# Expert loop of a mixture-of-experts layer: gate and up product in three fp32r parts, and their weights laid down in one run per partition

## The edit

Rows and gate and up weights are each split into a rounded fp32r part (`_hi`, written by ScalarE) and the rest (`_lo`, the difference, written by VectorE), and each float32 matmul becomes three fp32r matmuls: hi by hi, hi by lo, lo by hi. ScalarE now takes both halves of the rows and both halves of 4,096 weight elements per partition; VectorE subtracts the same pieces. The rest of the weights has the place of the raw weights, so refills still wait for `hidden`. VectorE makes the weights' rest for tile n+2 ahead of the gating of tile n+1. Gate and up weights lie apart in the buffer, so that a load writes 8 KB in one run per partition in place of eight runs of 1 KB. `mm_parts` was there already:

```diff
--- before.py
+++ after.py
@@ -168,6 +168,10 @@
         y_e = [work(D) for _ in range(2)]
         assert at[0] <= 9 * D
         lng2, lnb2 = reg_lat[:, 0:D], reg_lat[:, D:2 * D]
+        xgT_hi = [parts_at(f"xgT_hi{i}", "reg_work", (2 + i) * D, [P, KD, P]) for i in range(2)]
+        xgT_lo = [parts_at(f"xgT_lo{i}", "reg_klo", i * D, [P, KD, P]) for i in range(2)]
+        wgu_hi = [parts_at(f"wgu_hi{i}", "reg_x", i * KD * 2 * FF, [P, 2, KD, FF]) for i in range(2)]
+        wgu_lo = [parts_at(f"wgu_lo{i}", r, 0, [P, 2, KD, FF]) for i, r in enumerate(("reg_mod", "reg_up"))]
 
         te_cmp = reg_lat[:, 2 * D:2 * D + E]
         place = reg_lat[:, 4 * D:4 * D + T * E].rearrange("p (t e) -> p t e", e=E)
@@ -177,8 +181,8 @@
         hot_dv = reg_x[:, 2 * D:2 * D + TOPK * T * 2 * TILES_MAX].rearrange("p (a n j) -> p a n j", n=TOPK * T, a=2)
         over = reg_x[:, 7 * D + TOPK * T * E:7 * D + 3 * T * E].rearrange("p (e t) -> p e t", t=T)
 
-        wgu = [reg_mod[:, 0:KD * 2 * FF].rearrange("p (k n) -> p k n", k=KD),
-               reg_up[:, 0:KD * 2 * FF].rearrange("p (k n) -> p k n", k=KD)]
+        wgu = [reg_mod[:, 0:KD * 2 * FF].rearrange("p (g k n) -> p g k n", g=2, k=KD),
+               reg_up[:, 0:KD * 2 * FF].rearrange("p (g k n) -> p g k n", g=2, k=KD)]
         wdn = [reg_mod[:, KD * 2 * FF:KD * 2 * FF + 2 * D].rearrange("p (k n) -> p k n", k=2),
                reg_up[:, KD * 2 * FF:KD * 2 * FF + 2 * D].rearrange("p (k n) -> p k n", k=2)]
 
@@ -350,6 +354,8 @@
         table_done = sem("table_done")
         ld_gu = [sem(f"ld_gu{i}") for i in range(2)]
         ld_dn = [sem(f"ld_dn{i}") for i in range(2)]
+        gu_hi = sem("gu_hi")
+        gu_lo = sem("gu_lo")
         idx_set = sem("idx_set")
         gathered = [sem(f"gathered{i}") for i in range(2)]
         xgT_done = sem("xgT_done")
@@ -462,8 +468,8 @@
                 return sp.value_load(te_i[0:1, bass.ds(j, 1)], min_val=0, max_val=E - 1)
 
             def load_gate_up(e, b):
-                for w, at0 in ((w_gate, 0), (w_up, FF)):
-                    sp.dma_start(wgu[b][:, :, at0:at0 + FF],
+                for g, w in enumerate((w_gate, w_up)):
+                    sp.dma_start(wgu[b][:, g],
                                  w[0, bass.ds(e, 1)].rearrange("o (p k) n -> p (o k) n", p=P)).then_inc(ld_gu[b], 16)
 
             def load_down(e, b):
@@ -802,7 +808,6 @@
 
                 pe.wait_ge(gathered[b], i * 16 + 16)
                 if not (isinstance(i, int) and i == 0 and b == 0):
-                    pe.wait_ge(xgT_outA, i * 2 + b)
                     pe.wait_ge(xgT_outV, i * 2 + b)
                 rows = xg[b].rearrange("p (q k) -> p k q", k=KD)
                 for half in range(2):
@@ -812,11 +817,12 @@
 
             def hidden(i, b):
 
-                pe.wait_ge(ld_gu[b], i * 32 + 32)
-                pe.wait_ge(xgT_outA, i * 2 + (b + 1))
                 pe.wait_ge(xgT_outV, i * 2 + (b + 1))
                 for k in range(KD):
-                    ins = mm(PS[:, 2 + b, :], xgT[b][:, k, :], wgu[b][:, k, :], k == 0, k == KD - 1)
+                    if k % 4 == 0:
+                        pe.wait_ge(gu_lo, i * 4 + (2 * b + k // 4 + 1))
+                    ins = mm_parts(PS[:, 2 + b, :].rearrange("p (g n) -> p g n", g=2), xgT_hi[b][:, k, :], xgT_lo[b][:, k, :],
+                                   wgu_hi[b][:, :, k, :], wgu_lo[b][:, :, k, :], k == 0, k == KD - 1)
                 ins.then_inc(hid_done, 1)
 
             def turn_hidden(i, b):
@@ -1008,17 +1014,32 @@
 
             def rows_out(i, b):
                 act.wait_ge(xgT_done, i * 2 + (b + 1))
-                nc.scalar.activation(xgT[b][:, 0:4, :], PS[:, 0, :].rearrange("p (k q) -> p k q", k=4), ACT.Copy).then_inc(xgT_outA, 1)
+                for half in range(2):
+                    nc.scalar.activation(xgT_hi[b][:, half * 4:half * 4 + 4, :],
+                                         PS[:, half, :].rearrange("p (k q) -> p k q", k=4), ACT.Copy).then_inc(xgT_outA, 1)
+
+            def round_gu(i, b):
+
+                act.wait_ge(ld_gu[b], i * 32 + 32)
+                if not isinstance(i, int):
+                    act.wait_ge(hid_done, i * 2 + (b - 1))
+                for half in range(2):
+                    ks = slice(half * 4, half * 4 + 4)
+                    nc.scalar.activation(wgu_hi[b][:, :, ks, :], wgu[b][:, :, ks, :], ACT.Copy).then_inc(gu_hi, 1)
 
             def silu(i, b):
                 act.wait_ge(hid_done, i * 2 + (b + 1))
                 nc.scalar.activation(sil[b], PS[:, 2 + b, 0:FF], ACT.Silu).then_inc(silu_done, 1)
 
+            act.wait_ge(w_acc, 1)
+            round_gu(0, 0)
             rows_out(0, 0)
+            round_gu(0, 1)
             silu(0, 0)
             rows_out(0, 1)
             with act.Fori(0, rounds) as i:
                 for b in range(2):
+                    round_gu(i + 1, b)
                     silu(i + b, 1 - b)
                     rows_out(i + 1, b)
             silu(rounds, 1)
@@ -1372,8 +1393,20 @@
             rounds = dve.value_load(rounds_i[0:1, 0:1], min_val=T - 1, max_val=TILES_MAX // 2 - 1)
 
             def rows_out(i, b):
-                dve.wait_ge(xgT_done, i * 2 + (b + 1))
-                dve_.tensor_copy(xgT[b][:, 4:8, :], PS[:, 1, :].rearrange("p (k q) -> p k q", k=4)).then_inc(xgT_outV, 1)
+                for half in range(2):
+                    ks = slice(half * 4, half * 4 + 4)
+                    dve.wait_ge(xgT_outA, i * 4 + (2 * b + half + 1))
+                    ins = dve_.tensor_tensor(xgT_lo[b][:, ks, :], PS[:, half, :].rearrange("p (k q) -> p k q", k=4),
+                                             xgT_hi[b][:, ks, :].bitcast(F32), ALU.subtract)
+                ins.then_inc(xgT_outV, 1)
+
+            def rest_gu(i, b):
+
+                for half in range(2):
+                    ks = slice(half * 4, half * 4 + 4)
+                    dve.wait_ge(gu_hi, i * 4 + (2 * b + half + 1))
+                    dve_.tensor_tensor(wgu_lo[b][:, :, ks, :], wgu[b][:, :, ks, :], wgu_hi[b][:, :, ks, :].bitcast(F32),
+                                       ALU.subtract).then_inc(gu_lo, 1)
 
             def gated(i, b):
                 dve.wait_ge(silu_done, i * 2 + (b + 1))
@@ -1391,12 +1424,15 @@
                                           scalar=slot_w[:, bass.ds(i * 2 + b, 1)], in1=g2p, op0=ALU.mult, op1=ALU.mult).then_inc(ye_out, 1)
 
             dve.sem_inc(ye_out, 1)
+            rest_gu(0, 0)
             rows_out(0, 0)
+            rest_gu(0, 1)
             gated(0, 0)
             rows_out(0, 1)
             with dve.Fori(0, rounds) as i:
                 for b in range(2):
                     hidden_out(i, b)
+                    rest_gu(i + 1, b)
                     gated(i + b, 1 - b)
                     rows_out(i + 1, b)
                     result_out(i, b)
```

## What the kernel has to compute

```python
# t = h.reshape(N, D): N = 1024, D = 1024, 32 experts, EXPERT_FF = 256
for e in range(N_EXPERTS):
    he = jax.nn.silu(t @ w_gate[e]) * (t @ w_up[e])
    out = out + gates[:, e:e + 1] * (he @ w_down[e]).astype(jnp.float32)
```

## Baseline

| | before |
|---|---|
| median of 3 runs | 1230.78 us (1230.17 to 1232.31) |
| profiled execution, its span | 1227.6 us |
| busy: PE, VectorE, ScalarE, GpSimd | 1131.0, 607.3, 292.8, 237.5 us |
| 860 to 940 us (inside the expert loop): PE, VectorE, ScalarE busy | 80.00, 19.13, 6.87 us of 80 |
| same stretch: granted TensorE clock, DMA share | 1.00, 0.91 |
| 860 to 1020 us: DMA | 313 GB/s; gate and up weights move in packets of 1 KB |
| 5 to 25 us (loads with runs of 8 KB): DMA | 381 GB/s |

### One profiled run, no edit

One profiled execution on the slowest core, in us unless ns is written; L12 is line 12 of the kernel. 1 busy time (PEld: TensorE's weight loads), 2 busy tenths in 40 slices (PEclk: granted clock), 3 DMA queues, 4 the chain that ended last, 5 costly groups with the idle time before them and its releaser, 6 DMA issues.

```text
span 1227.6 us, 17502 instructions
## 1 busy us (share of the span) xinstructions
PE 1131.0 (92%) x5806; PEld 813.1 (66%) x5806; DVE 607.3 (49%) x1190; ACT 292.8 (24%) x653; POOL 237.5 (19%) x270
## 2 busy tenths in 40 slices
PE   0999799999999999999999958999999999999962
PEld 0656699999999999997888846454455454545421
DVE  7296456666666565566477772222222222222238
ACT  0432533334333333334221110000000000000102
POOL 1000211111111111114233321112212211211227
PEclk9999899999999999999999965999999999999997
DMA  9977100000000000001112106888988999998755
GB/s 344 333 285 271 48 8 8 6 6 7 6 6 6 13 6 6 6 0 34 36 69 70 69 35 229 282 305 295 324 305 309 325 318 320 343 320 305 279 223 203
DMA packets 128273, 195.27 MB, mean 159 GB/s; under 512 B 33778, under 2 KB 107506, under 8 KB 120306
## 3 DMA queue, kind: packets, MB, share of 16 engines
q1 hardware_dynamic: 117588, 178.08, 42.3%
q0 software_dynamic: 10656, 16.80, 3.8%
HBM read 189.60 MB, written 27.26 MB: 177 GB/s over the span
## 4 chain that ended last, share of the span: by engine, by line
PE 88%; DVE 8%; DMA 2%; issue 1%; ACT 1%; POOLq 0%; DVEq 0%; SPq 0%; POOL 0%; ACTq 0%
PE banks L518 76%; PE banks L647 5%; PE banks L810 3%; DVE reg_mod L1064 2%; PE banks L616 1%; PE banks L825 1%; PE banks L749 1%; PE banks L675 1%; PE banks L528 1%; DMA reg_mod<-in_b_mod_dram 1%; DVE reg_x L1425 0%; DVE reg_up L1420 0%; DVE bn L1421 0%; PE banks L560 0%; DVE bn L1422 0%
## 5 line engine op out<-in xcount | busy, mean ns | idle before, releaser
L518 PE MATMUL banks<-reg_mod,reg_work 128*128 128x512 f32 x432 | 193.6, 598 | 0.9 <-DVE reg_work L1376 0.9
L518 PE MATMUL banks<-reg_up,reg_work 128*128 128x512 f32 x432 | 191.5, 593 | 1.9 <-DVE reg_work L1384 1.6
L518 PE MATMUL banks<-reg_work 128*128 128x64 f32 x1152 | 145.0, 271 | 1.5 <-DVE reg_h L1162 1.4
L518 PEld LDWEIGHTS banks<-reg_work 128*128 128x128 f32 x1152 | 139.0, 192 | 4.4 <-DVE reg_work L1139 1.5
L518 PEld LDWEIGHTS banks<-reg_mod,reg_work 128*128 128x128 f32 x432 | 80.3, 192 | 89.2 <-issue 89.2
L518 PEld LDWEIGHTS banks<-reg_up,reg_work 128*128 128x128 f32 x432 | 79.4, 191 | 88.3 <-issue 86.1
L928 ACT ACTIVATE reg_work<-banks,neg_max 128x128 f32<-128x128 f32 (+7 forms) x128 | 94.9, 742 | 179.0 <-DVE neg_max L1129 170.4
L1139 DVE COPY reg_work<-banks 128x512 f32<-128x512 f32 (+1 forms) x192 | 100.0, 547 | 52.6 <-PE banks L647 52.5
L1380 DVE TENSOR_TENSOR reg_work<-banks,reg_work 128x256 f32<-128x256 f32 x36 | 15.3, 425 | 214.3 <-ACT reg_work L1015 214.3
L1129 DVE TENSOR_REDUCE neg_max<-banks 128x1 f32<-128x128 f32 (+7 forms) x128 | 96.9, 757 | 35.6 <-PE banks L518 33.2
L1015 ACT ACTIVATE reg_work<-banks 128x256 f32<-128x256 f32 x36 | 13.8, 384 | 353.4 <-PE banks L518 353.4
(11 more groups left out here) (258 smaller groups left out, 1692.6 us busy)
## 6 DMA issues: line engine op xcount, KB each, us to landing
reg_mod<-in_w_gate_dram SPq DMA_DIRECT2D x18, 1024.0 KB, 5.9
reg_mod<-in_w_up_dram SPq DMA_DIRECT2D x18, 1024.0 KB, 8.2
reg_mod<-in_w_down_dram SPq DMA_DIRECT2D x18, 1024.0 KB, 7.0
reg_up<-in_w_gate_dram SPq DMA_DIRECT2D x18, 1024.0 KB, 5.8
reg_up<-in_w_up_dram SPq DMA_DIRECT2D x18, 1024.0 KB, 8.1
reg_up<-in_w_down_dram SPq DMA_DIRECT2D x18, 1024.0 KB, 7.1
reg_up<-in_w_mod_dram SPq DMA_DIRECT2D x16, 1024.0 KB, 5.8
reg_x<-in_x_dram SPq DMA_DIRECT2D x2, 2048.0 KB, 14.3
```

The source lines that it names most:

```text
L518: return nc.tensor.matmul(o, a, b, start=start, stop=stop, skip_group_check=True)
```

## Timing with the edit

The kernel now needs 0.78% more time.

| | before | changed |
|---|---|---|
| median | 1230.99 us (1230.17 to 1232.31, 4 runs) | 1240.71 us (1237.82 to 1244.52, 4 runs) |
| profiled execution, its span | 1227.6 us | 1237.0 us |
| 860 to 940 us: PE, VectorE, ScalarE busy | 80.00, 19.13, 6.87 us | 74.57, 54.16, 35.74 us |
| issue of the first to the last gate load of the loop | 767.95 to 1142.25 us, 11.34 a tile | 769.04 to 1151.37 us, 11.59 a tile |

The ratio is 1.0078 (95% interval 1.0056 to 1.0101): the kernel became slower by 0.8%. Of the 9.4 us between the two spans, 1.1 lie ahead of the first gate load in the loop, 8.0 in the 33 tiles between the first and the last one, and 0.3 behind it (85.35 us before, 85.63 after). So the loop lost the time, and it lost it although its TensorE work became shorter.

The account below looks back on a forecast made before the run. The prediction took the refill chain of one buffer, over two tiles, to bound the loop. From 1230.8 us it took 19 (0.57 x 34 tiles) and added 4 for the first tile: 1216 us, 8 times in 10 between 1196 and 1238.

Parts of the forecast that it names:

- TensorE's saving: In the expert loop, 24 fp32r matmuls take 5.5 us where 16 float32 passes took 6.9: 1.4 us less.
- The chain as the new limit: In the expert loop, the refill chain of one buffer limits: 21.7 us for two tiles, 10.85 each.
- The landing: In the refill chain, gate and up weights land 7.5 us after `hidden` ends, against about 8.9 before.
- The start: In the first tile, the weights must be split before VectorE gets to its rows: about 4 us more.
- The other side: In the loop, loads land no sooner than before: 11.55 us a tile, kernel 1239 us; chance of slower 0.18.

## Review

### Why the forecast was wrong

The forecast was 1216 us, in a range of 1196 to 1238, with a chance of 0.75 for faster. Measured were 1240.7 us against 1231.0, a ratio of 1.0078. The main cause: gate and up weights used to go from the load straight to TensorE, with time to spare, and now pass through ScalarE and VectorE first, in series with the gating and the rows of VectorE's queue. The chain from one load into a buffer to the next took 22.08 us for two tiles in a typical pair (8.06 for the landing, 14.02 behind it) and up to 25.9. The loop took 11.59 us a tile, where TensorE had needed 11.42 at its steady pace before the change (11.34 with the loop's start). Without the loads of gate and up weights the same split and the same matmuls took 10.03 us a tile and the whole kernel 1189 us. With VectorE's second subtraction merely moved behind the rows it took 1222.7 us, a ratio of 0.9939 (0.9921 to 0.9958) to the kernel before.

Point by point:

1. TensorE's saving. The forecast took 0.229 us from one fp32r matmul to the next, so 5.5 us for 24 where 16 float32 passes took 6.9. Right: the chain of waits shows 5.75 us for the 24 with the last one's tail, and without the loads the tile took 10.03 us, where the forecast gave 10.05 as TensorE's limit.
2. The chain as the new limit. Right: the forecast named it, and its parts from the landing to the end of the matmuls were forecast as 14.2 us and measured as 13.9 (1.95 to VectorE's start, 4.50 for two subtractions, then gating, rows and matmuls; 14.02 up to the next load's issue).
3. The landing. Wrong, and this is the step that failed: the term was mis-sized. The forecast put 7.5 us from the end of the matmuls to the landing, where it took the kernel before to need 8.9. It gave no sum for the 7.5; what stands beside it is that large loads elsewhere moved 381 GB/s where the loop moved 313. Measured were 8.7 us: 0.2 to SyncE's first issue, 0.4 to the second, the `up` load's, and 8.1 (the median) from there to the landing. In the kernel before they were 9.0: 0.2, 0.7 and 8.2. So 0.3 us came of the 1.4 that were hoped for, most of it because SyncE's first issue took 0.33 us in place of 0.55. The layout alone, in the kernel with float32 matmuls, made the 8.2 to 9.0, at a DMA share of 0.86 in place of 0.91. A rate over many loads in flight says little of the latency of one. With 8.7 + 13.9 the chain is 22.6 us, 11.3 a tile: a gain of 0.1 us a tile over the kernel before in place of 0.57. Over the 33 tiles of the loop the mis-sized landing is (8.7 - 7.5) / 2 x 33 = 20 us, of the 25 between the forecast and the measured time; the parts behind it, 0.3 us shorter than forecast, give 5 back.
4. The full clock taken for every tile. The forecast had no term for waits that bring the clock down. Of the 16 pairs of tiles of one buffer, 11 ran at a granted clock of 1.00 and took 22.7 us in the mean, 11.37 a tile, which is the pace of before; four ran at 0.93 and took 24.6. These four are some 7.5 us of the kernel's time. In such a pair TensorE had first waited, and then its clock stood at half for about 3.4 us; but the weights also landed later there (9.2 us after the first issue, in the mean of both buffers, against 8.6 in the pairs at 1.00). How the 7.5 us divide between the two is open. Four small matmuls of constants per tile, put in to hold the clock up, gave 1237.4 us (ratio 1.0062, 1.0039 to 1.0085), 3 us less and not clear of the noise. They raised TensorE's own need from 10.03 to 10.93 us a tile, so that this run does not price the falls either.
5. The start. Forecast 4 us, measured 1.1 us up to the first refill and 2.6 up to the second. Mis-sized, of little weight.
6. The other side. The forecast's rival, that loads land no sooner than before, with 11.55 us a tile and 1239 us, came in almost to the number (11.59 and 1240.7). It had the right mechanism and was given too little chance: the only evidence against it was a throughput. That its number fits so well is in part luck: its chain of 23.1 us was 0.5 too long and its start 1.4 too long, and the pairs with a lower clock, for which it had no term, made up for both.

DMA volume is not what sets the pace, though it has a small part: without the down weights' loads the DMA share fell from 0.84 to 0.58, the median landing from 8.1 to 7.6 us, and the kernel still took 1237.6 us. On run length, the page "DMA: Bandwidth & Descriptors" of the Trainium skill (section Specifications) puts the smallest transfer for full rate at 512 bytes. The trace agrees in so far as runs of 1 KB and of 8 KB, both above that, moved 313 and 314 GB/s and landed after 8.2 and 9.0 us in the float32 kernel, whose pace TensorE set. It does not make run length harmless: the split kernel with runs of 1 KB took 1272.1 us, 31 more than with 8 KB; in it a load landed 0.7 us later and the clock was 0.93 in place of 0.98 in the loop. How these two share the 31 us is open.

### What to carry to other kernels

Before a loaded tile gets a pass of preparation, write out the chain of one buffer from its refill to the next one, with the measured landing of that very load, and compare it with the pace for as many tiles as there are buffers; a higher throughput is no earlier landing. Where the sum comes near the pace, keep in front of the consumer only what its first half needs: moving VectorE's second subtraction behind the gating and the rows was worth 18 us here. And take the landing as a spread, read inside the loop (here 7.0 to 9.8 us), for in a loop without reserve each landing goes into the time.

### What the runs showed of the hardware

A small GpSimd copy of one element per partition, 0.20 us otherwise, took 2.25 us when it met one of VectorE's new subtractions, which read two tiles from SBUF and take 2.29 us. In the changed kernel, where this befell one pair of copies in the loop (VectorE, then GpSimd):

```profile
958.70 4.50 DVE L1408 TENSOR_TENSOR wgu_lo<-reg_mod,wgu_hi 128x2048 fp32r<-128x2048 f32 x2 [1.48 <-ACT wgu_hi L1028]
```

```profile
958.78 2.25 POOL L1569 COPY idx_now<-idx_u 128x1 uint32 x1
960.99 2.25 POOL L1570 COPY dst_now<-dst_u 128x1 uint32 x1
```

They end as the two subtractions end. The Trainium skill's page "SBUF — State Buffer", section "SBUF: two separate sides", says that VectorE and GpSimd share a pair of SBUF ports under an exclusive lock, taken among others by a VectorE instruction with two SBUF inputs against a GpSimd instruction that reads SBUF; by that rule the copy waits for the whole subtraction, and the trace agrees (0.20 to 2.25 us). It cost nothing here: in a kernel without the loop's loads of gate and up weights GpSimd met the subtractions in every tile and was busy 40.18 of 80 us (16.46 in the changed kernel), and the tile still took 10.03 us.

TensorE's granted clock fell to half, 1.2 of 2.4 GHz, in the middle of the loop. In the changed kernel, up to 955.83 us, TensorE had waited 2.12 us for the gated product and 0.77 us for the rows' rest, with one short group of transposes between them; about 0.8 us later its matmuls were 0.43 us apart in place of 0.23, for some 3 us. Three more falls between 780 and 1150 us came within 1 us of the second of two such waits (1.22 to 2.00 us, then 0.77); but up to 1111.26 us waits of 1.64 and 0.77 us left the clock at 1.00. With eight small matmuls of constants, 1.8 us a tile, behind the down matmuls the clock stayed at 1.00 in every stretch of 80 us between 780 and 1100, but the kernel took 1252.9 us: they cost more than they gave.

The same landing varies in a loop that repeats exactly. In the float32 kernels, where TensorE set 11.42 us for each tile but the first, the `up` load of 1 MB, issued right behind a `gate` load of the same size, landed after 7.9 to 10.8 us with runs of 1 KB (33 of 34 within 9.2) and after 6.9 to 10.5 us with runs of 8 KB (median 9.0).
